# Convolution in eight phases of 16 channels, shuffles in two halves, gMLP product ahead of U, two up units kept a pass later

### Which function is being tuned?

```python
y = rms_norm(h, mix_norm_g)
z = y @ w_in + b_in                 # 2048 columns: conv value | conv gate | gMLP u | gMLP v
a = a_val * sigmoid(a_gate)
a = causal_dwconv(a, conv_w, conv_b)            # 31 taps, 512 channels
out_a = silu(layer_norm(a, ln_g, ln_b))
u = gelu(b_u); v = layer_norm(gelu(b_v))        # 128-frame blocks, 8 heads of 64 channels
sp = einsum("hts,bnshd->bnthd", tril(w_s), v) + b_s
out_b = u * sp
h = h + concat([out_a, out_b]) @ w_out
y2 = rms_norm(h, ffn_norm_g)
up = causal_dwconv(y2 @ w_up, conv_f_w, conv_f_b)   # 3 taps, 2 x 2816 channels
gate, val = split(up)
h = h + (silu(gate) * val) @ w_down
out = rms_norm(h, final_norm_g)
```

### Which lines change?

The convolution goes from 4 phases of 32 channels to 8 phases of 16, with 5 shifts for each phase in place of 9: for one chunk of 128 channels 40 products of 64 columns in place of 36 products of 128. Its weights fill five units of 1 MB in place of four of 1.125 MB. Each shuffle takes 8 DMAs of 16 partitions in place of 4 of 32; from the second tile on they are issued by ScalarE in two halves, one pair of up products apart, and in the opening half by ScalarE and half by SyncE. In the opening the gMLP product S comes ahead of the U projection, its scale and bias (`mba`) are done apart from the product with u (`mb`), and the layer norm's inputs lie in another buffer. Up units 8 and 10 of the eleven are cast in the second pass too and kept there. The squares for a norm wait for the accumulator slot that they use and not for all gates of the pass.

```diff
+SLOT_EL = 4096
 CONV_K = 31
-NPH = 4
-NSH = 9
+NPH = 8
+NCH = 128 // NPH
+NSH = 5
+HC = NSH - 1
 MB = TT // NPH
 
 C_G1, C_G2, C_G3 = 0, 8, 16
...
-    return "cast" if m == 1 or (m == 2 and u >= U_DN) else "load"
...
+    return "cast" if m <= kept_at(u) else "load"
...
-    return 2 if u >= U_DN else 1
...
+    return 2 if u >= U_DN or u in (U_DN - 3, U_DN - 1) else 1
...
     if s == "C":
-        return U_CV + item[2]
...
+        return (U_CV + item[2], U_CV + item[2] + 1)
...
-            p += [("cw", 1, 0), ("cw", 1, 1)] if (c, m) == (0, 1) else [("cw", 1, 2 + m)] if c == 2 else []
+            p += [("cw", 1, 0), ("cw", 1, 1)] if (c, m) == (0, 1) else [("cw", 1, 2), ("cw", 1, 3)][m:m + 1] + [("cw", 1, 4)] * m if c == 2 else []
...
     p += [("bk", 1), ("bk", 0), ("keep", 3)]
-    p += [("U", m, c) for m in both for c in range(4)] + [("gel", 0, (), range(4)), ("gel", 1, (), range(4))]
     p += [("rs", c) for c in range(4)]
-    p += [("S", m, c) for m in both for c in range(4)] + [("mb", m, c) for m in both for c in range(4)]
-    p += [("ylc", 1, range(4)), ("ME", 1), ("lna", 1), ("ylc", 0, range(4)), ("ME", 0), ("ra", 1)]
-    p += [("lnb", 1, range(4)), ("sil", 1)]
+    p += [("S", m, c) for m in (1, 0) for c in range(4)] + [("mba", 1, c) for c in range(4)]
+    p += [("U", 0, c) for c in range(4)] + [("gel", 0, (), range(4))] + [("mb", 0, c) for c in range(4)]
+    p += [("U", 1, c) for c in range(3)] + [("ylc", 1, range(4)), ("ME", 1), ("U", 1, 3), ("lna", 1)]
+    p += [("gel", 1, (), range(4)), ("ylc", 0, range(4)), ("ME", 0), ("ra", 1)]
+    p += [("lnb", 1, range(4)), ("sil", 1)] + [("mb", 1, c) for c in range(4)]
...
-                p += {6: [("cw", m, 0)], 7: [("cw", m, 1)], 9: [("cw", m, 2)], 11: [("cw", m, 3)]}.get(j, [])
+                p += {6: [("cw", m, 0)], 7: [("cw", m, 1)], 8: [("cw", m, 2)], 10: [("cw", m, 3)], 11: [("cw", m, 4)]}.get(j, [])
...
-                    5: [("ain", m), ("B", m, 2), ("vb", m, 2), ("B", m, 3), ("vb", m, 3)],
-                    6: [("U", m, 0), ("U", m, 1), ("gel", m, (0, 1), (0, 1))],
+                    5: [("ain", m, (0, 1, 2, 3)), ("B", m, 2), ("vb", m, 2), ("B", m, 3), ("vb", m, 3)],
+                    6: [("ain", m, (4, 5, 6, 7)), ("U", m, 0), ("U", m, 1), ("gel", m, (0, 1), (0, 1))],
...
-                    14: [("bk", m)],
+                    14: [("bk", m, (0, 1, 2, 3))],
+                    15: [("bk", m, (4, 5, 6, 7))],
...
+    ffn_of = lambda s, m: {"sq1": m - 2, "sq2": m - 1, "sq3": m}[s]
+    first_pair = {}
+    for (s, m, _), n in pair_no.items():
+        first_pair.setdefault(ffn_of(s, m), n)
+
+    def pair_place(s, m, k):
+
+        n = pair_no[s, m, k // 2]
+        return n, NFC * ffn_of(s, m) + n - first_pair[ffn_of(s, m)]
...
+        s1 = [xbuf[0][:, 6, :], xbuf[0][:, 7, :], th[0][:], th[1][:]]
+        yc1 = g[:, 3:11, :]
...
-        cwt = [flat(g[:, 3:12, :]), flat(g[:, 12:21, :]), flat(sym[:, 0:9, :]), flat(sym[:, 9:18, :])]
+        cwt = [flat(g[:, 3:11, :]), flat(g[:, 11:19, :]), flat(sq), flat(y), flat(mx)]
...
                     ch = it[2]
-                    if m < 2:
-                        cw = cwt[ch]
-                        e.wait_ge(d_cw, ch + 1)
-                    else:
-                        cw = ring[weights(it)]
                     if ch == 0:
-                        e.wait_ge(s_ain, 64 * max(m, 1))
+                        e.wait_ge(s_ain, 128 * max(m, 1))
                     o = bank(b0, d_cc, n_cv(m, ch))
-                    for q in range(4):
+                    at = None
+                    for q in range(NPH):
                         for d in range(1 if m == 0 else 0, NSH):
-                            w = cw[:, (q * NSH + d) * 128:(q * NSH + d + 1) * 128]
+                            k, row = divmod((ch * NPH + q) * NSH + d, 32)
+                            if k != at:
+                                at = k
+                                if m < 2:
+                                    cw = cwt[k]
+                                    e.wait_ge(d_cw, k + 1)
+                                else:
+                                    cw = ring[weights(it, U_CV + k)]
+                            w = cw[:, row * 128:(row + 1) * 128]
...
-                n = pair_no[s, m, k // 2]
+                n, place = pair_place(s, m, k)
                 if k % 2 == 0:
-                    e.wait_ge(p_g, NFC * {"sq1": m - 2, "sq2": m - 1, "sq3": m}[s])
-                    if n >= NSET:
+                    if n - first_pair[ffn_of(s, m)] < NSET:
+                        e.wait_ge(p_g, place - NSET + 1)
+                    else:
                         e.wait_ge(p_sq, n - NSET + 1)
-                i = e.activation(out=acc[n % NSET][:, k % 2, :], in_=in_, func=AF.Square)
+                i = e.activation(out=acc[place % NSET][:, k % 2, :], in_=in_, func=AF.Square)
                 if k % 2 == 1:
                     i.then_inc(a_qp, 1)
...
+                    if m == 2 and c == 0:
+                        e.wait_ge(d_mb, 8)
...
-                    for q in range(4):
-                        e.dma_start(out=aph[:, q, :, :], in_=a[32 * q:32 * q + 32, :, :, :]).then_inc(s_ain, 16)
...
-                elif s == "bk":
+                    for q in range(0, NPH, 2) if m == 1 else it[2]:
+                        e.dma_start(out=aph[:, q, :, :], in_=a[NCH * q:NCH * q + NCH, :, :, :]).then_inc(s_ain, 16)
+                elif s == "bk" and m > 0:
                     e.wait_ge(d_cc, n_cv(m, 3))
                     if m >= 2:
                         e.wait_ge(d_mb, 4 * m + 4)
-                    for q in range(4):
-                        if m == 0:
-                            e.dma_start(out=cuh_t[32 * q:32 * q + 32, :, :], in_=cvh_t[:, q, :]).then_inc(s_bkh, 16)
-                        else:
-                            e.dma_start(out=cuc[32 * q:32 * q + 32, :, :, :], in_=vtc[:, q, :, :]).then_inc(s_bk, 16)
+                    for q in range(0, NPH, 2) if m == 1 else it[2]:
+                        e.dma_start(out=cuc[NCH * q:NCH * q + NCH, :, :, :], in_=vtc[:, q, :, :]).then_inc(s_bk, 16)
                 elif s == "ylc":
                     if it[2][0] == 0:
-                        e.wait_ge(*((s_bkh, 64) if m == 0 else (s_bk, 64 * m)))
-                        e.wait_ge(pe_u, 4 * m + 4)
-                        e.wait_ge(pe_b, n_v(m, 0 if m == 0 else 3))
+                        e.wait_ge(*((s_bkh, 128) if m == 0 else (s_bk, 128 * m)))
+                        if m < 2:
+                            e.wait_ge(pe_c, 8)
+                        else:
+                            e.wait_ge(pe_u, 4 * m + 4)
+                            e.wait_ge(pe_b, n_v(m, 3))
                     for c in it[2]:
                         yl, y2c = yc_of(m)[:, c, :], yc_of(m)[:, 4 + c, :]
                         src = cuh[:, c, :]
...
+                elif s == "mba":
+                    c = it[2]
+                    e.wait_ge(pe_s, n_s(m, c))
+                    if c == 0:
+                        e.wait_ge(d_bsb, 4)
+                    e.scalar_tensor_tensor(out=s1[c].rearrange("p (b t) -> p b t", t=128),
+                                           in0=ps[:, bank_no[("S", m, c, 0)], :].rearrange("p (b t) -> p b t", t=128),
+                                           scalar=vcol(C_LBG + c), in1=bsb[:, c:c + 1, :].to_broadcast([128, 4, 128]),
+                                           op0=ALU.mult, op1=ALU.add).then_inc(d_ma, 1)
                 elif s == "mb":
                     c = it[2]
-                    e.wait_ge(pe_s, 4 * m + c + 1)
+                    if m == 1:
+                        e.wait_ge(a_gu, 4 * m + c + 1)
+                        e.wait_ge(d_ma, c + 1)
+                        e.tensor_tensor(out=mx[:, 4 + c, :], in0=s1[c], in1=gu1[:, c, :], op=ALU.mult).then_inc(d_mb, 1)
+                        continue
...
-                    for q in range(4):
-                        w = cw[:, q * NSH * 128:(q + 1) * NSH * 128].rearrange("x (d c p) -> x d c p", d=NSH, p=NPH)
+                    r = 32 * k
+                    while r < 32 * k + 32:
+                        grp, d = divmod(r, NSH)
+                        nd = min(NSH - d, 32 * k + 32 - r)
+                        w = cw[:, (r - 32 * k) * 128:(r - 32 * k + nd) * 128].rearrange("x (d c p) -> x d c p", d=nd, p=NPH)
                         i = e.tensor_tensor(
-                            out=w, in0=caw[:, 4 * ch + q, :, :].unsqueeze(2).to_broadcast([128, NSH, 32, NPH]),
-                            in1=same.unsqueeze(1).to_broadcast([128, NSH, 32, NPH]), op=ALU.mult)
+                            out=w, in0=caw[:, grp, d:d + nd, :].unsqueeze(2).to_broadcast([128, nd, NCH, NPH]),
+                            in1=same.unsqueeze(1).to_broadcast([128, nd, NCH, NPH]), op=ALU.mult)
+                        r += nd
                     i.then_inc(d_cw, 1)
...
-                u = unit_of(it)
```

(88 more changed lines are left out.)

60 lines of the change are left out of this document (29 added, 31 removed).

### Where does the old version spend its time?

How to read it: one execution, slowest core, us unless ns; L and a number is a source line. 1 busy time by engine, 2 the same in 40 slices (tenths; PEclk the granted TensorE clock), 3 DMA queues, 4 the chain that set the end, 5 groups by cost and what they waited for, 6 DMA issues and landing times.

```text
span 1512.5 us, 25335 instructions; the slowest of 8 cores (1505.3 to 1512.5 us)
## 1 busy us (share of the span) xinstructions
PE 1411.9 (93%) x8036; PEld 677.6 (45%) x8036; DVE 892.0 (59%) x1738; ACT 891.3 (59%) x1327; POOL 574.4 (38%) x484
## 2 busy tenths in 40 slices
PE   4868977799999999999999999999999999999996
PEld 2523444344554445444454445444454445544442
DVE  3655585454684557655585556754585556844742
ACT  3175644646667467756658376755658466755751
POOL 0001344522464334622355234632346223622751
PEclk9978998999999999999999999999999999999998
DMA  9899889876699967945687547945677556845642
GB/s 192 158 215 274 175 185 242 189 137 177 190 247 244 251 186 246 258 136 177 206 236 217 163 144 242 265 133 194 188 239 227 154 168 197 256 133 168 200 130 75
DMA packets 151138, 295.54 MB, mean 195 GB/s; under 512 B 6496, under 2 KB 47584, under 8 KB 148832
## 3 DMA queue, kind: packets, MB, share of 16 engines
q1 hardware_dynamic: 123792, 251.70, 54.1%
q0 software_dynamic: 17424, 29.36, 13.7%
q10 hardware_dynamic: 9792, 12.86, 3.7%
HBM read 265.31 MB, written 45.09 MB: 205 GB/s over the span
## 4 chain that ended last, share of the span: by engine, by line
PE 71%; DMA 9%; ACT 6%; DVE 5%; issue 5%; POOL 3%; ACTq 1%; DVEq 0%; SPq 0%; POOLq 0%
PE ps L577 28%; PE ps L601 16%; PE ps L505 11%; PE ps L563 7%; DMA cu<-vt 4%; PE ps L513 3%; PE ps L544 3%; DMA ring<-wup 2%; PE ps L484 2%; DMA kept<-ring 2%; POOL sym L1069 1%; DVE vb L884 1%; POOL g L1023 1%; DVE acc L992 1%; ACT acc L765 1%
## 5 line engine op out<-in xcount | busy, mean ns | idle before, releaser
L577 PE MATMUL ps<-sym,ring 128*128 128x512 bf16 x2816 | 637.1, 383 | 23.1 <-DVE uh L997 11.0
L577 PEld LDWEIGHTS ps<-sym,ring 128*128 128x128 bf16 x2816 | 274.0, 98 | 354.6 <-issue 38.8
L1087 POOL TENSOR_TENSOR acc<-acc,bb 128x511 f32<-128x511 f32 x176 | 223.4, 1269 | 513.4 <-DVE acc L994 513.3
L601 PE MATMUL ps<-g,ring 128*128 128x512 bf16 x1408 | 311.7, 382 | 0.7 <-DVE uh L997 0.7
L760 ACT ACTIVATE acc<-ps,vecs_s 128x512 f32<-128x512 f32 x176 | 136.7, 777 | 268.3 <-PE ps L577 254.8
L989 DVE SCALAR_TENSOR_TENSOR acc<-ps,vecs_s,acc 128x510 f32<-128x510 f32 x176 | 131.4, 747 | 216.7 <-ACT bb L762 212.9
L1023 POOL TENSOR_TENSOR g<-acc 128x512 bf16<-128x512 f32 x176 | 226.7, 1290 | 0.0
L601 PEld LDWEIGHTS ps<-g,ring 128*128 128x128 bf16 x1408 | 138.5, 98 | 169.6 <-issue 6.1
L1069 POOL TENSOR_TENSOR sym<-acc 128x512 bf16<-128x512 f32 x76 | 95.4, 1270 | 230.0 <-ACT acc L624 230.0
L505 PE MATMUL ps<-y,ring 128*128 128x512 bf16 x768 | 176.5, 384 | 0.0
L624 ACT ACTIVATE acc<-xb 128x512 f32<-128x512 f32 x152 | 88.0, 623 | 135.2 <-DVE xb L960 78.0
(11 more groups left out here) (111 smaller groups left out, 1175.7 us busy)
## 6 DMA issues: line engine op xcount, KB each, us to landing
ring<-kept SPq DMA_DIRECT2D x119, 1024.0 KB, 6.3
ring<-kept SPq DMA_DIRECT2D x48, 704.0 KB, 4.4
ring<-kept SPq DMA_DIRECT2D x24, 1152.0 KB, 8.3
kept<-ring SPq DMA_DIRECT2D x17, 1024.0 KB, 14.7
xb<-xt SPq DMA_DIRECT2D x16, 1024.0 KB, 8.7
out<-xb SPq DMA_DIRECT2D x32, 512.0 KB, 3.2
ring<-wup POOLq DMA_DIRECT2D x11, 1024.0 KB, 16.9
ring<-wdn POOLq DMA_DIRECT2D x16, 704.0 KB, 13.2
```

The source lines that it names most:

```text
L577: i = e.matmul(o, sv[:, k, col:col + 128], y[:, k, :], start=k == 0, stop=k == KD - 1)
L601: ins = e.matmul(o, rv[:, c, i * 128:(i + 1) * 128], g[:, 11 * h + c, :], start=h == 0 and c == 0, stop=h == 1 and c == 10)
L1087: e.tensor_tensor(out=ag[:, 1:TT], in0=ag[:, 1:TT], in1=bbuf[q % 2][:, 0:TT - 1], op=ALU.add).then_inc(p_add, 1)
```

### What were the times without the change?

| what | before |
|---|---|
| device time, median (three runs) | 1510.12 us (1509.6 to 1511.61) |
| the profiled execution: its time, its span | 1514.05 us, 1512.5 us |
| spans of the eight cores | 1505.3 to 1512.5 us |
| TensorE matmul busy | 1411.9 us, 93%, 8036 instructions |
| VectorE, ScalarE, GpSimd busy | 892.0, 891.3, 574.4 us |
| HBM read, written | 265.31 MB, 45.09 MB |
| chain that ended last | PE 71%, DMA 9%, ACT 6%, DVE 5%, issue 5%, POOL 3% |

### What was expected?

It took TensorE to bound the kernel from the second pass on. Gains of 16 us in six passes, 6 to 9 in the opening and some 6 in the first pass, less 3 in the second, made about 27: 1483 us, range 1467 to 1499.

### Faster or slower?

Change in run time: +3.5%.

The changed kernel takes 1564.86 us against 1510.86 us for the kernel before on the same chip, a ratio of 1.035 (95% interval 1.0321 to 1.0379). The forecast was 1483 us, range 1467 to 1499. One of the four runs of the changed kernel (1720.22 us) was in a slower state, with a lower granted clock on one die; the ratio leaves it out, the median does not.

The account below looks back on a forecast made before the run.

Parts of the forecast that it names:

- the fifth unit: In the first pass: half a megabyte more of convolution weights, set against two writes of 1 MB less.
- A convolution chunk at about 1.1 us: Convolution on TensorE: 40 matmuls of 64 columns at about 28 ns each, in place of 36 taking 2.02 us.
- 3.7 us less per pass: From the second pass on: four shorter convolution chunks save 3.7 us; 2.7 us kept in each of six passes, 16 us.
- 2.5 us of issues less 1.3 us: After the fourth chunk: four more ScalarE issues at 0.62 us cost 2.5 us; squares starting earlier pay about 1.3 us.
- up products without a gap: From the second pass on TensorE bounds the kernel: the chain of waits runs through 22 pairs of up products.
- The path from the last chunk to the statistics of the norm: Fourth chunk to statistics product, off TensorE: more ScalarE issues ahead, second half a pair later but with half the bytes.
- The strongest way to slower, 1532 us: Second half lands a pair late in six passes, late casts stall the second pass 8 us, opening DMA-bound; slower 0.07.
- The opening, forecast 6 to 9 us shorter: Before the first pass: U products moved behind the gMLP product, with convolution and split issues, gain 6 to 9 us.
- the U products as hidden: Opening: U products (10.13 us) put behind the gMLP product hide that part of the VectorE work.
- The first pass, forecast 6 us shorter: First pass, DMA share 0.95: fewer bytes written and casts starting earlier pass the gain on and add some 6 us.
- The second, forecast 3 us longer by the two late casts: Second pass: gets two casts where the DMA share is already 1.02, minus 3 us of the gain.

### Why was the prediction wrong?

The main cause of the loss is the order in which the slots of the weight ring come free. The convolution's matrices went from four ring units that each held one chunk to five that straddle the chunks, in a ring of five slots. The weights for pair 14 of a pass's 22 pairs of up products could then be asked for one chunk later, and three loads came free together at the moment when the shuffle back starts (the DMAs that bring the convolution's result back for the layer norm). With this order alone put into the kernel with four phases (and small shuffle DMAs) it went from 1.0039 to 1.0274 of the time before; with it taken out of the changed kernel (one unit for each chunk, the last eight products of a chunk using its first eight matrices again) it went from 1.035 to 1.0092. That is 2.3 to 2.6 of the 3.5%, or 35 to 39 us. The second of these runs also loads 1 MB less in a pass; the first has no bytes more than its base, so it is the order that counts. The rest of the distance to the forecast is mainly gain that did not come: nothing was earned of what was forecast for the passes, the opening and the first pass.

The prediction saw the fifth unit only as half a megabyte more to move. That was the step that failed: it summed instructions and bytes, and left the time at which each load may start as it was. In the pass shown, the load for pair 14 went out at 797.73 us, 5.5 us before TensorE was ready for it, where before it had gone out 20 us ahead; and the layer norm's first input stood 5.89 us for the shuffle back, where before it stood 0.43 us. A list of the units with the unit whose end frees each slot, made from the plan, would have shown it without a run.

Point by point:

- A convolution chunk at about 1.1 us: right. It took 1.18 us against 2.02 us, 29.5 ns for each product of 64 columns with its own 128x128 matrix, where 28 ns was forecast.
- 3.7 us less per pass, of which 2.7 us were to be kept (its own terms, 2.5 us of issues less 1.3 us, leave 2.5 us): wrong. TensorE did 3.3 us less, but the two chunks ahead of the gMLP product only made it wait for ScalarE and VectorE, 2.2 us in place of 0.6 us. With these two chunks done twice, 2.4 us more work in a pass, the kernel took 1.0347 of the time before, the same as without. The trace before could have told this: the forecast read its chain as up products without a gap, but behind the second chunk that chain left TensorE for ScalarE and VectorE and came back at the gMLP product, so what is saved on TensorE ahead of that product is waited for there:

```profile
761.35 3.26 DVE vb L884 x4
...
765.53 0.41 PE ps L524 x8
```

- With the ring's old order, too, the shorter convolution won nothing. A pass of eight phases took 174.3 us, against 173.0 us with four phases and eight half-sized shuffle DMAs: TensorE waited 5.7 us in a pass against 2.8 us, mostly at the gMLP product and for accumulators.
- The path from the last chunk to the statistics of the norm, forecast 1.2 us longer: it took 4.7 us longer (41.2 us before, 45.9 us after, from the start of pair 14). The cause was not the halves nor the issues: issuing the shuffle back whole changed nothing (1.0354), and eight small DMAs in halves cost the kernel with four phases 0.39%. It was the loads beside the shuffle: with the down loads held back until it had landed, its DMAs landed in 5.6 us in place of 11.6 us (medians), the path took 41.6 us in the same pass, and the changed kernel went from 1.035 to 1.0227. In the 25 us from the start of pair 14 SyncE's queue, which carries the loads, had 74.2% and the shuffle 20.5% of the DMA engines' time; before, from 784 to 800 us, it was 63.0% and 36.8%. The Trainium skill, "DMA: Bandwidth & Descriptors", section "Queues, rings and completion order", says that each DMA engine goes round its queues packet by packet; by that the shuffle takes turns with the loads for as long as SyncE's queue has any. The shares agree with that; the order of single packets is not shown.
- The clock was not in the sum at all. Behind a wait of 1.93 us the granted clock read 0.57 over 4 us and one pair of up products took 5.31 us in place of 3.62 us; behind 4.76 us it read 0.60. Over a pass this is 3.0 us, nearly all that the convolution saved.
- The strongest way to slower, 1532 us, had the right place (the shuffle back late in every pass) and the wrong reason: a half leaving a pair later. With four phases and the shuffles in halves 0.39 to 0.45% is what that costs.
- The opening, forecast 6 to 9 us shorter, gave nothing: the first pass starts at 126.6 us against 126.5 us. The output projection starts at 96.4 us against 95.7 us: it now waits 7.2 us for the gMLP's last multiplications, which the change puts behind the layer norm on VectorE; before, it waited 4.1 us for the convolution branch's activation on ScalarE. The forecast had counted the U products as hidden and not what came to stand in their place.
- The first pass, forecast 6 us shorter because less is moved: it took 0.2 us more, 230.2 us. From 190 to 301 us the DMA share did fall, from 0.95 to 0.88, but TensorE was busy 81.35 us in place of 83.39 us, so the bytes alone did not set the time; what did is not shown. The second, forecast 3 us longer by the two late casts: 13.4 us longer. With these casts put back into the first pass the second fell by 6.7 us and the first grew by 2.9 us, 1.0327 in all (interval 1.0259 to 1.0395), which cannot be told from the 1.035 of the changed kernel.

What stays open: how the 0.9% that is left with the ring's old order divides between the late casts (the second pass still took 182.7 us there), the wait at the gMLP product with its clock, and the shuffle's halves. No run takes out two of them together. Both runs on the ring's order change the number of units and their straddling at once, so the two are not told apart. Nor was the changed convolution with whole chunks in larger slots tried.

### What carries over to other kernels?

When a change alters the number or the size of the units in a prefetch ring, list for each unit whose last use frees its slot, before summing any time: a load that may start one stage later can become a wait, and loads that come free together are a burst on whatever transfer starts there. Where it can be had, keep units aligned with the steps that use them. And look at what the engine meets next before counting saved time: 2.4 us of TensorE work ahead of a product that waited for other engines cost nothing when it was added, and what was saved there was waited away.

### What did the runs show of the hardware?

A short wait could cost about twice its length: TensorE stood 1.93 us, with two groups of eight gMLP products and a wait of 0.28 us behind it, and the next 16 up products took 5.31 us in place of 3.62 us at a granted clock of 0.57. The kernel before, which stood 0.59 us and 0.27 us at the same place, kept 1.00 (765 to 769 us). In the third to sixth pass after the change, waits of 2.86, 1.93, 2.01 and 1.98 us were followed by pairs of 5.15, 5.31, 4.80 and 3.63 us, so the fall does not follow from the length of the wait alone.

The shuffle back moved 1.05 MB in both kernels, in 576 packets before and 1152 after. How fast it landed went by the loads beside it more than by the size of its DMAs. DMAs of 128 KB took 11.6 us in the changed kernel (median of the third to sixth pass), 8.9 us with the ring's old order and 5.6 us with the down loads held back. With four phases, DMAs of 128 KB took 8.0 us, and those of 256 KB in the kernel before 9.6 us.
